# Redistributing the work beside the attention steps of a fused decoder layer: a lead and a deferred tail for each slot

## The diff under test

A lead and a tail for each slot.

A slot's work is cut in two. The lead (layer norm, keys, values, queries, `dz`) still goes beside the steps of the slot before, or for `dz` of its own. The tail (memory branch, pool branch, merge, output) is taken from one queue over all slots, in amounts that follow the count of steps, so it may run in later slots. For that the transposed rows of each slot are stored to DRAM (`xTd`) and read back into `xTt` when the tail comes to them, and the attention result goes through DRAM too (`odd`, into one `o_diff`). The first head of the next pair waits for that store, as its buffer is the store's source. Rows of the other core's chunk and of the own chunk now share one buffer `xT`, one after the other, with weight loads of their own for each; `merged` gets its own buffer. The memory's keys and values and the halo row leave the prologue. Casts at the start: four instead of eight, and the rest at other places. E4 and E5 come 8 and 10 steps after a pair of heads, instead of 7 and 8. The steps of slot 7 are no longer cut into halves with work between. The scratch of `z` and `g` is merged into `tg` (3) and `mg` (5).

```diff
@@ -203,20 +197,67 @@
     return out
 
 
-def period_leads(j):
-    out = lead_memory(j)
-    pool = lead_pool(j)
-    ln = lead_ln(j + 1) if j < LAST else []
-    if j == 0:
-        out += braid(pool, ln[:14]) + [("pmap", j, 3)] + ln[14:]
-    else:
-        merge = lead_merge(j - 1)
-        out += merge[:36] + braid(merge[36:], ln[:5])
-        out += pool[:1] + ln[5:6] + pool[1:2] + ln[6:9] + braid(braid(pool[2:], lead_outs(j - 1)), ln[9:14])
-        out += [("pmap", j, 3)] + ln[14:]
-    if j < LAST:
-        out += lead_kv(j + 1) + [("q", j + 1, hp) for hp in range(3)]
+def lead(s):
+
+    ln = lead_ln(s, ("oth", "own"))
+    a, b = ln.index(("T", s, "oth", 3)) + 1, ln.index(("T", s, "own", 0))
+    return ln[:a] + braid(lead_kv(s, "oth"), ln[a:b]) + ln[b:] + lead_kv(s, "own")
+
+
+def tail(s):
+    out = braid(lead_memory(s), lead_pool(s))
+    if s == 0:
+        out = ([("uh", 0, g) for g in range(4)] + [("mk", hd) for hd in range(4)] + [("mv", 0), ("mv", 1)]) + out
+    if s < LAST:
+        out += lead_merge(s) + lead_outs(s)
     return out
+
+
+def plan_periods(n):
+
+
+    tails = collections.deque(item for s in SLOTS for item in tail(s))
+    leads = {}
+    for j in SLOTS:
+        early = [("q", j, 3)]
+        if j == 0:
+            early += [("ln1", 0, "halo", 0), ("ln3", 0, "halo", 0), ("T", 0, "halo", 0)]
+        leads[j] = (early, collections.deque([("z", "dz", j, i) for i in range(4)] + (lead(j + 1) if j < LAST else [])),
+                    [("q", j + 1, hp) for hp in range(3)] if j < LAST else [])
+    total = sum(whole(item) for j in SLOTS for part in leads[j] for item in part) + sum(whole(item) for item in tails)
+    rate = total / sum(n)
+    spent, outs, vs = 0, 0, 0
+    periods = []
+    for j in SLOTS:
+        early, todo, late = leads[j]
+        out = list(early)
+        spent += sum(whole(item) for item in out) + sum(whole(item) for item in todo) + sum(whole(item) for item in late)
+        budget = max(0, rate * sum(n[:j + 1]) - spent)
+        full = sum(pace(item) for item in todo)
+        mine, given, since = 0, 0, 2
+
+        while todo or (tails and (given < budget or j == LAST)):
+
+
+            may_lead = (bool(todo) and not (todo[0][0] == "v" and outs % 8)
+                        and not (todo[0][0] == "z" and j and (
+                            since < 2 or (out[-1][0] == "g" and j) or (todo[0][3] == 3 and given < 40))))
+            may_tail = bool(tails) and not (tails[0][0] == "out" and vs % 4)
+            want_tail = not todo or (given < budget and given * full <= mine * budget)
+            if may_tail and ((want_tail and not (may_lead and todo[0][0] == "z")) or not may_lead):
+                item = tails.popleft()
+                given += whole(item)
+                outs += item[0] == "out"
+                since += 1
+            else:
+                item = todo.popleft()
+                mine += pace(item)
+                vs += item[0] == "v"
+                since = 0 if item[0] == "z" else since
+            out.append(item)
+        spent += given
+        periods.append(out + late)
+    return periods
 
 
...
@@ -225,6 +266,15 @@
 
 def weight(item):
     return 4 if item[0] in HALVED else WEIGHT.get(item[0], 0)
+
+
+def whole(item):
+
+    return 8 if item[0] in HALVED else 6 if item[0] == "msum" else weight(item)
+
+
+def pace(item):
+    return {"ln1": 2, "ln3": 4}.get(item[0], whole(item))
 
 
 def follow(leads):
@@ -262,17 +312,9 @@
 
 
 def prologue_leads():
-    ln = lead_ln(0)
-    own = ([("k", 0, "own", hp) for hp in range(4)] + [("v", 0, "own", tt) for tt in range(4)]
-           + [("q", 0, hp) for hp in range(3)])
-    out = ln[:15] + braid(own, ln[15:])
-    out += [("k", 0, "oth", hp) for hp in range(4)] + [("v", 0, "oth", tt) for tt in range(4)]
-    out += [("mk", hd) for hd in range(4)]
-    return out + [("ln1", 0, "halo", 0), ("mv", 0), ("ln3", 0, "halo", 0), ("mv", 1), ("T", 0, "halo", 0)]
-
-
-
-APART = (7,)
+    ln = lead_ln(0, ("own", "oth"))
+    own = lead_kv(0, "own") + [("q", 0, hp) for hp in range(3)]
+    return ln[:15] + braid(own, ln[15:]) + lead_kv(0, "oth")
 
 
...
-                             ((1, "E1"), (3, "E2"), (4, "E2b"), (6, "E3"), (7, "E4"), (8, "E5")))
-
+                             ((1, "E1"), (3, "E2"), (4, "E2b"), (6, "E3"), (8, "E4"), (10, "E5")))
+
+    periods = plan_periods([len(steps[j]) for j in SLOTS])
     for j in SLOTS:
-        todo = collections.deque(follow(period_leads(j)))
+        todo = collections.deque(follow(periods[j]))
         total = sum(weight(item) for item in todo)
         n = len(steps[j])
         done, inside, opened = 0, False, None
...
         for i, s in enumerate(steps[j]):
-            if j in APART and len(s.halves) == 2:
-                order.append(("S", s, (0,)))
-                other(i + 0.4)
-                order.append(("S", s, (1,)))
-            else:
-                order.append(("S", s, s.halves))
+            order.append(("S", s, s.halves))
...
+
+    xTd = nc.dram_tensor("xtd", [NSLOT, 128, 8 * CH], BF16).ap()
+    odd = nc.dram_tensor("odd", [NSLOT, 4, 128, CH], BF16).ap()
...
-    xT = [sb("xT%d" % i, [128, 8, CH], BF16) for i in range(2)]
-    xTo = sb("xTo", [128, 8, CH], BF16)
-    merged = xTo
+    xT = sb("xT", [128, 8, CH], BF16)
+    xTt = sb("xTt", [128, 8, CH], BF16)
+    merged = sb("merged", [128, 8, CH], BF16)
...
+    odst = ea[:, CH:CH + CH // 2].bitcast(BF16)
     esc = sb("esc", [128, 16], F32)
     erc = sb("erc", [128, 8], F32)
-    memTb = PTs[0][:, :, :].rearrange("p a (b m) -> p (a b) m", m=256)
+    memTb = merged[:, :, 0:256]
...
+    for s in SLOTS:
+        begin(max(POS["g", s - 1, 7, NORDER[2]] if s else POS["uh", 0, 3], POS["T", s, "own", 3]), POS["mq", s, 0], ("xt", s))
+        begin(max(POS["y", s - 1, 7, 1] if s else -1, POS["E5", s, 3]), POS["y", s, 0, 1], ("od", s))
...
-    NAHEAD = 8
-    CASTAT = {NEED[CASTS[i - NAHEAD]]: c for i, c in enumerate(CASTS) if i >= NAHEAD}
+    NFIRST = 4
+    CASTAT = {}
+    for i, c in enumerate(CASTS[NFIRST:]):
+        CASTAT.setdefault(NEED[CASTS[max(i - 2, min(i, 2))]], []).append(c)
...
@@ -997,9 +1057,9 @@
                 e.wait_ge(pe, nPE["values", LASTSTEP[j, h].no])
                 if h % 2 == 0:
                     if h:
-                        e.wait_ge(dve, nDVE["read", ("E5", j, h // 2 - 1)])
+                        e.wait_ge(S["od"], N["od"][j, h // 2 - 1])
                     elif j:
-                        e.wait_ge(dve, nDVE["read", ("E5", j - 1, 3)])
+                        e.wait_ge(S["od"], N["od"][j - 1, 3])
...
-                e.tensor_tensor(out=o_diff[j % 2][:, hp, :], in0=psum(item), in1=ea[:, 0:CH], op=ALU.mult).then_inc(dve, 1)
+                e.tensor_tensor(out=odst, in0=psum(item), in1=ea[:, 0:CH], op=ALU.mult).then_inc(dve, 1)
...
+                    e.wait_ge(S["xst"], N["xst"][s - 1])
                 e.wait_ge(pe, nPE[item])
...
                 if n == NORDER[1]:
                     e.tensor_tensor(out=m0[:, :], in0=m0[:, :], in1=m[:, :], op=ALU.add).then_inc(pool, 1)
                     nPOOL.mark(("two", s, dt_))
                     continue
                 if dt_ == 0:
-                    if s < LAST:
-                        e.wait_ge(pe, nPE["v", s + 1, "oth", 3])
-                    else:
...
                 N["vb", i % NKV].mark(i)
+            elif what == "xt":
+                e.wait_ge(pe, nPE["g", i - 1, 7, NORDER[2]] if i else nPE["uh", 0, 3])
+                e.wait_ge(S["xst"], N["xst"][i])
+                e.dma_start(out=xTt[:, :, :].rearrange("p a b -> p (a b)"), in_=xTd[i, :, :]).then_inc(S["xt"], 16)
+                N["xt"].mark(i)
+            elif what == "od":
+                if i:
+                    e.wait_ge(pe, nPE["y", i - 1, 7, 1])
+                e.wait_ge(S["od"], N["od"][i, 3])
+                e.dma_start(out=o_diff[:, :, :], in_=odd[i, :, :, :].rearrange("h p c -> p h c")).then_inc(S["odt"], 16)
...
                 N["sum"].mark(key)
+            elif kind == "T" and item[2:] == ("own", 3):
+                if reader(item) == "act":
+                    e.wait_ge(act, nACT["read", item])
+                else:
+                    e.wait_ge(dve, nDVE["read", item])
+                e.dma_start(out=xTd[item[1], :, :], in_=xT[:, :, :].rearrange("p a b -> p (a b)")).then_inc(S["xst"], 16)
+                N["xst"].mark(item[1])
+            elif kind == "E5":
+                _, j, hp = item
+                e.wait_ge(dve, nDVE["read", item])
+                e.dma_start(out=odd[j, hp, :, :], in_=odst).then_inc(S["od"], 16)
+                N["od"].mark((j, hp))
...
```

More of the change, by code:

```diff
@@ L131, in lead_memory @@
 def lead_memory(j):
-    out = [("q", j, 3), ("z", "dz", j, 0)]
+    out = []
     for i in range(4):
@@ L137, in lead_memory @@
             out += [("mo", j, i - 1), ("msum", j, i - 1)]
[L138 to L142, removed]
+        out += [("z", "mz", j, i), ("ms", j, i, 0), ("ms", j, i, 1)]
```

(132 more changed lines are left out.)

18 lines of the change are left out of this document (8 added, 10 removed).

## What the kernel has to compute

```python
def hybrid_layer(x, mem, ...):            # x is already layer_norm(x, ln_in_g, ln_in_b)
    pool_u, pool_z, dq_, dk_, dv_, diff_z, mq_, mem_z, gates = split(x @ w_in)
    o_pool = causal_pool(pool_u) @ pool_w * pool_scale * silu(pool_z)
    # 8 heads, two softmax maps each, causal, ALiBi; far keys of steep heads are skipped
    att = softmax(q0 @ k0.T + bias) @ v - lam * softmax(q1 @ k1.T + bias) @ v
    o_diff = rms_norm(att, diff_norm_g) * (1 - lam_init) * silu(diff_z)
    o_mem = memory_cross_attention(mq, mk, mv) * silu(mem_z)
    merged = sum over n of sigmoid(gates[n] + b_gate[n]) * (o[n] @ w_branch[n])
    return layer_norm(ALPHA * x + merged @ w_out, ln_out_g, ln_out_b)
```

## The kernel as it stood

| what | value |
|---|---|
| median of 3 runs | 3324.11 us (3323.21 to 3346.3) |
| the profiled execution's own time | 3326.66 us |
| its span on the slowest core (core 4) | 3325.1 us (cores 3293.0 to 3325.1) |
| TensorE (PE) busy | 2578.7 us, 78% |
| ScalarE (ACT) busy | 1829.6 us, 55% |
| VectorE (DVE) busy | 1458.8 us, 44% |
| chain that ended last | PE 56%, DVE 12%, DMA 11%, issue 11%, ACT 6% |
| mean granted TensorE clock, core 4 | 0.902 |

### Profiler output for the unedited kernel

The page is one execution under the profiler, slowest core; times in us unless marked ns, Lnnn a source line. Parts: engine busy times, 40 slices in busy tenths (PEclk is TensorE's granted clock), DMA queues, the critical chain, the costliest instruction groups (busy, mean ns, idle before and its releaser), DMA issues.

```text
span 3325.1 us, 51830 instructions; the slowest of 8 cores (3293.0 to 3325.1 us)
## 1 busy us (share of the span) xinstructions
PE 2578.7 (78%) x13883; PEld 1075.3 (32%) x14152; DVE 1458.8 (44%) x2263; ACT 1829.6 (55%) x1967; POOL 471.9 (14%) x464
## 2 busy tenths in 40 slices
PE   2165488878986989787986878868788778899977
PEld 1022233323432333333332333323333232333333
DVE  3134644674467335644356233562333542322245
ACT  1012134534763567455774667746677565788841
POOL 2001201320122002200122001220011200001112
PEclk9577689988997999888998999989999898999989
DMA  9994445443444334443344333443333342223333
GB/s 170 172 162 88 124 107 116 142 149 97 109 142 142 98 87 122 144 122 84 96 136 137 102 76 90 128 128 100 78 85 101 113 118 69 65 75 79 92 100 116
DMA packets 444763, 370.72 MB, mean 111 GB/s; under 512 B 258192, under 2 KB 332560, under 8 KB 444496
## 3 DMA queue, kind: packets, MB, share of 16 engines
q1 hardware_dynamic: 433072, 344.45, 37.2%
q0 software_dynamic: 11424, 22.94, 5.9%
HBM read 335.13 MB, written 72.88 MB: 123 GB/s over the span
## 4 chain that ended last, share of the span: by engine, by line
PE 56%; DVE 12%; DMA 11%; issue 11%; ACT 6%; POOL 2%; SPq 1%; DVEq 0%; ACTq 0%; POOLq 0%
PE ps L664 29%; PE ps L739 15%; PE ps L714 8%; ACT sb_pt L892 6%; DMA hres<-sb_row 3%; DMA sb_er<-recd 2%; DMA sb_wr<-wbf_cb 1%; PE ps L760 1%; DVE sb_ea L1021 1%; PE ps L751 1%; DVE sb_row L1057 1%; DMA wbf_v<-w_v 1%; DVE sb_row L1248 1%; PE ps L770 1%; DVE sb_er L1008 1%
## 5 line engine op out<-in xcount | busy, mean ns | idle before, releaser
L892 ACT ACTIVATE sb_pt<-ps,sb_bmr 128x1024 bf16<-128x1024 f32 (+3 forms) x1596 | 1614.6, 1060 | 1115.1 <-PE ps L714 879.1
L664 PE MATMUL ps<-sb_xT,sb_wr 128*128 128x512 bf16 x3212 | 864.8, 396 | 122.2 <-DMA sb_wr<-wbf_cb 59.2
L739 PE MATMUL ps<-sb_pt,sb_vbuf 128*128 128x512 bf16 (+3 forms) x3121 | 811.4, 381 | 61.9 <-DVE sb_er L1008 23.6
L664 PEld LDWEIGHTS ps<-sb_xT,sb_wr 128*128 128x128 bf16 x3328 | 302.3, 101 | 533.0 <-issue 265.9
L739 PEld LDWEIGHTS ps<-sb_pt,sb_vbuf 128*128 128x128 bf16 x3192 | 294.7, 101 | 424.3 <-issue 158.6
L714 PE MATMUL ps<-sb_QX,sb_kbuf 32*128 32x512 bf16 (+3 forms) x1610 | 313.4, 384 | 80.0 <-ACT sb_pt L892 74.7
L714 PE MATMUL ps<-sb_QT,sb_kbuf 32*128 32x512 bf16 (+3 forms) x1582 | 308.4, 384 | 69.3 <-ACT sb_pt L892 56.7
L1210 DVE COPY sb_tg<-ps 128x512 f32<-128x512 f32 x192 | 132.5, 690 | 393.6 <-PE ps L664 393.6
L664 PE MATMUL ps<-sb_wv,sb_xTo 128*128 128x512 bf16 x738 | 198.0, 398 | 27.4 <-DVE sb_xT L1079 11.2
L1300 POOL TENSOR_TENSOR sb_erc<-sb_erc,sb_expo 128x8 f32<-128x8 f32 x32 | 53.9, 1683 | 1148.8 <-DVE sb_erc L1037 1148.8
L1223 DVE SCALAR_TENSOR_TENSOR sb_mg<-sb_tg,ps 128x512 f32<-128x512 f32 x192 | 131.3, 686 | 153.4 <-PE ps L664 145.5
(11 more groups left out here) (116 smaller groups left out, 2319.1 us busy)
## 6 DMA issues: line engine op xcount, KB each, us to landing
sb_wr<-wbf_cb SPq DMA_DIRECT2D x424, 256.0 KB, 3.2
sb_wbr<-wbf_br SPq DMA_DIRECT2D x64, 384.0 KB, 3.4
sb_row<-x_own SPq DMA_DIRECT2D x32, 512.0 KB, 4.0
sb_row<-x_oth SPq DMA_DIRECT2D x32, 512.0 KB, 4.4
hres<-sb_row SPq DMA_DIRECT2D x32, 512.0 KB, 3.0
sb_er<-recd SPq DMA_DIRECT2D x64, 256.0 KB, 4.2
sb_row<-hres SPq DMA_DIRECT2D x32, 512.0 KB, 3.8
sb_wv<-wbf_out SPq DMA_DIRECT2D x16, 1024.0 KB, 7.3
```

The source lines that it names most:

```text
L664: ins = e.matmul(out, lhsT=l, rhs=r, start=(n == 0), stop=(n == len(pairs) - 1))
L739: ins = e.matmul(ps[:, (4 + c) * 512 + lo:(5 + c) * 512], lhsT=vb[:, tile_of(s, half), c0:c0 + 128], rhs=pt[:, half, c * 512 + lo:(c + 1) ...
L892: e.activation(out=pt[:, half, :].rearrange("p (c q) -> p c q", c=2)[:, :, lo:CH], in_=ps[:, 2 * half * 512:(2 * half + 2) * 512].rearrang ...
```

## Measured

New time over old: 1.0084, so slower.

The kernel with the change takes 3352.33 us (median of 16 runs), the kernel before 3323.66 us: a ratio of 1.0084, 95% interval 1.0064 to 1.0104. By this ratio it is 28 us slower, where 144 us less had been forecast. The profiled execution of after spans 3348.8 us on its slowest core, core 7.

The account below looks back on a forecast made before the run. TensorE was taken to bound the kernel, busy 93.17 of 100 us where work is dense. Gains of 154 us less 10 us of new waits gave 144 us, 3324 to 3180 us, with a range from 3085 to 3285.

Parts of the forecast that it names:

- this store, the reloads and the added weight loads: New waits on DMA engines with room (0.39 busy), for the result's store, row reloads and twice the value-weight loads: 10 us lost.
- the way to a slower kernel: Deferred tail stalls next heads behind stores, ScalarE waits grow by half in late slots: some 3380 us; slower by over 1%, 0.08.
- the terms of gain: Opening 68 us, layer norms 35, later E4 25, thin stretches 26: 154 us of gain before 10 us of new waits.
- Layer norms paced among other items: In the middle, layer norms spread among tail items: 35 of 54.3 us of TensorE's waits for normalised rows counted as gain.
- E4 a step later: In the middle, the later E4 should hide half of the 51.8 us of waits on the squared difference, 25 us.
- The opening: Halved casts and memory keys and values leaving the prologue remove half of 135.7 us of row and weight waits, 68 us.
- Thin stretches refilled: Three stretches like that at 1000 us, each 52 us from the dense rate, give back a sixth, 26 us.

Follow-up runs that it names:

- E5: Not a run: the last step of the kernel's serial chain after a pair of heads; after its matmuls VectorE writes the attention result to be stored.

## Afterwards

### Why the prediction was wrong

The forecast was 3180 us, a gain of 144; the kernel became 0.84% slower, 3352.33 us against 3323.66. Of the 172 us between the two, some 37 are a wait that was priced too low, and some 135 are gains that were counted and did not come. The first is what made the kernel slower than before, the second is most of the miss.

**The main cause of the slower kernel is one new wait: the first head of each pair waits for the store of the pair before to land in DRAM, and that costs about 47 us.** The prediction priced this store, the reloads and the added weight loads together at 10 us, because the DMA engines had room there (0.39 busy). That step failed: such a wait lasts until the store has landed, which took 2.0 us in the middle of 32 stores and up to 9.1, and the room that the DMA engines had on average did not make it nothing. The result's staging buffer is half of the buffer that the next pair's first head is copied into, so the store's flight stands between the normalising matmuls of one pair and the value matmuls of the next. VectorE sat idle 60.8 us for these stores, and TensorE behind it 47.7 us. With the staging moved to a buffer that is written some steps later, the same store in place, the ratio to before went from 1.0084 to 0.9942. With the amounts of work per slot put back as well, the wait still cost 42 us (1.0117 to 0.9990), and added with its reload alone to the kernel before it cost 23 us (1.0069). The prediction had named this stall as the way to a slower kernel, but only together with waits for ScalarE that grow by half; those did not grow (131.4 to 122.6 us). It gave slower by over 1% a chance of 0.08, and the time ended within 1%, to which it gave 0.07.

**Without that wait the gain is 0.58%, 19 us, where the terms of gain came to 154.** The step that failed here is to add up waits that the change takes from TensorE as if each were time.

- *Layer norms paced among other items, 35 us.* The wait did go, 54.3 to 7.8 us between 420 and 3220 us. The time did not. In the run with the old amounts per slot and no early wait for the store, the waits for normalised rows in the middle are gone too, and the kernel takes 0.9990 of before: TensorE waits 198.8 instead of 131.4 us for exponentials, and 38.2, 27.1 and 25.3 us instead of none, 15.0 and 3.9 for the merge, the gate copies and the memory sums. That run has the reloads and the added weight loads too, so that these waits came in the place of the others is the likely reading and is not shown.
- *E4 a step later, 25 us.* E4 is the step of the chain that sums the squared difference. Two runs without the early wait, which differ only in the places of E4 and E5, show what the later places do: TensorE's wait for the squared difference in the middle falls from 80.1 to 37.2 us, more than was forecast, its wait for the causal masks rises from 22.2 to 46.7, and the kernel is no faster (0.9942, against 0.9916 with the old places). The wait was removed and the time was not. In slot 0 the later places change nothing: when the next pair's first head ends, the planner puts all that is left of the chain in front of its copy, and as a head has 4 steps there, E4 and E5 stand behind the scores of steps 13, 21 and 29 in both kernels. Three of the four longest of these waits were there, 38.6 us in all before and 42.6 after.
- *The opening, 68 us.* The waits for cast weights in the first 420 us fell from 63.2 to 21.0 us; those for normalised rows rose from 72.5 to 93.2, and the prologue went from 201 to 187 us with 34 fewer matmuls in it. The casts beside it were not halved: 10 were issued in the first 200 us, against 13 before. Putting the old places of the casts back left the time where it was (1.0076 against 1.0084), so their places do not set it. What does is not shown; the DMA engines are still 0.91 busy over the prologue, and VectorE waits there 52.8 us for rows and 57.8 us for the stores of keys.
- *Thin stretches refilled, 26 us.* This came nearest: the deferral itself is worth 0.48%, 16 us, in the two runs without the early wait that differ only by it (with the wait in place 0.33%, which the noise covers). It moves more than it saves. In those two runs slots 0 to 2 became 154 us shorter by giving up 643 matmuls, and slots 5 to 7 took 122 us for 683 more.

**Equal work beside every step is not equal work in every microsecond.** Slot 1 after the change has 202.74 us of matmuls in 309 us, at a granted clock of 0.78; before it had 264.79 in 321, at 0.89 (the profile after, then before):

```profile
385.00:694.00 309.00, 202.74 (x1102) 86.65 (x1099) 122.01 (x205) 124.26 (x135) 34.62 (x32) 0.78 0.54 125
```

```profile
472.00:793.00 321.00, 264.79 (x1417) 114.05 (x1441) 182.74 (x281) 142.23 (x164) 61.36 (x56) 0.89 0.48 131
```

The slots with few steps became thinner, not fuller. They end four pairs of heads in 32 or 61 steps, and each pair has a chain of small DMAs (sums out, sums in, reciprocals out, reciprocals in). VectorE waited 114.1 us for the last of them over the span, 55.4 before. Where the way from one pair of heads to the next was made shorter, the slot followed in part: without the early wait for the store slots 1 and 2 became 17 and 13 us shorter by the median core, 31 of the 53 us by which slots, prologue and epilogue together became shorter. Slot 0 gave back 2 us, and what sets its length is not shown. That the work taken out of the first slots made the kernel slower was tried and fell: with the old amounts back in those slots the kernel stayed at 1.0117.

The Trainium skill, "DMA: Bandwidth & Descriptors", section "Latency and other measured facts", puts a DMA's fixed cost at about 2 us, most of it the receipt from the memory written, and smaller the lighter the load on it. The traces agree: the 128 KB stores of the attention result landed in 1.7 us at best and 2.0 in the middle, and the mean over slots 1 and 2, where weights are still being cast, was 4.2 and 5.4 us. The same page, section "Rules for kernel authors", advises to issue a DMA early and wait on its semaphore late. Here the late wait was worth 47 us.

What stays open: by which path the later E4 and E5 make TensorE wait for the masks (14.4 us before the change, 60.3 after, 46.7 without the early wait, 22.2 with E4 and E5 at their old places as well), what the reloads and the added weight loads cost, and how much of the slowdown of the late slots is more work and how much its order.

### What to carry to other kernels

When a result is sent through DRAM, look at who writes the staging buffer next: if that is the next item of a serial chain, the store's time to landing joins the chain, also where the DMA engines have room on average. Stage it in a buffer whose next writer comes later. And do not add up waits that a reordering removes; ask which producer the engine will meet next, since here the later E4 and E5 took 43 us off one wait of TensorE, put 24 on another, and the time did not fall.

### What the runs showed of the hardware

A store of 128 KB from SBUF to DRAM took between 1.7 and 9.1 us to land. The two longest, 8.7 and 9.1 us, were in slots 1 and 2, where the DMA engines were only 0.54 busy on average; during the flight of the first they were 0.68 busy (427.77 to 436.47 us). A mean share of the DMA engines over a slot says little about how long one small transfer in it takes.
